# Sums of four modulation tiles split over 64 partitions each, and turned instead of multiplied by ones

## The chip, the cores and the metric

The kernel runs on one NeuronCore of a Trainium2 chip. Its engines work side by side and meet at semaphores: TensorE (PE in the profile, with its weight loads as PEld), VectorE (DVE), ScalarE (ACT), GpSimd (POOL), and SyncE (SP), which here issues the large loads. The metric is the device time of one execution in microseconds (us). Before the change it is 2256.45 us, the median of three runs between 2256.39 and 2257.4.

## The reference, cut to what matters

Two residual layers work on 256 tokens of width 2048, all in fp32. Each layer has a mixer and a feed-forward part, and each part starts with a norm whose scale and shift come from a condition vector `c`:

```
c_act = jax.nn.silu(c)
mod = (c_act @ ada_w[layer] + ada_b[layer])[:, None, :]
sh_m, sc_m, g_m, sh_f, sc_f, g_f = jnp.split(mod, 6, axis=-1)
h = rmsnorm(x, norm_mix[layer]) * (1 + sc_m) + sh_m
...
x = x + g_m * mix
h = rmsnorm(x, norm_ffn[layer]) * (1 + sc_f) + sh_f
x = x + g_f * swiglu(h, ffn_w_gate[layer], ffn_w_up[layer], ffn_w_down[layer])
```

The change concerns `sh_f` and `sc_f` of layer 0: 4096 sums over 2048 rows of `ada_w`, a vector times a matrix of 32 MB.

## The kernel before, in words

**The stream of weights.** All weight matrices are cut into 776 pieces of 256 rows by 512 columns (128 partitions by 2 by 512, 512 KB). Two pieces are a unit, so there are 388 units. SP loads a piece into `raw`, ScalarE rounds it to `whi` (line 580), VectorE forms the rest `wlo` = `raw` - `whi` (line 950), and TensorE multiplies with both: the three matmuls of lines 1406, 1407 and 1408. One unit is 24 matmuls of 512 columns. ScalarE and VectorE work two units ahead: in the iteration of unit u they make the pieces of unit u+2.

**The modulation beside it.** `ada_w` is cut into 384 tiles of 128 partitions by 1024 (512 KB). They belong to 18 groups j, listed in `ADA`. Each VectorE step adds one tile, times one value of silu(c) per partition, into `acc[:, j % 2]` (line 979; the first step of a group is the plain product of line 975). A table `ADA_PACE` says how many steps stand in the iteration of each unit, mostly two. SP loads tile a only after step a-6 has been done.

**Groups 6 to 9** (`(0, SH_F, q)`) are the four quarters of `sh_f` and `sc_f` of layer 0. Each has 16 steps. A tile holds 512 columns of shift and the same 512 of scale, for 128 of the 2048 rows, so its 16 steps leave a sum per partition, and the 128 partitions still have to be added. `reduce_cols` (line 1461) does that with eight matmuls: 128 columns of `acc` are the weights, one column of ones is the moving operand. Eight numbers per partition come out, `keep_cols` (line 997) adds `ada_b`, and `quarter_gain` (line 1022) forms the factor `gsc`. The steps of the quarters stand in the iterations of units 44 to 52, 52 to 63, 64 to 71 and 72 to 79; their reduces in units 54, 65, 73 and 81.

**The norm before the feed-forward part** lies between units 59 and 60. `norm_first` on VectorE multiplies the last output block with its gate (line 1115), adds it to `x` (line 1121), and with ScalarE forms the mean square, the root, the scaled rows `xn`; TensorE turns them (line 1498), ScalarE (line 654) and VectorE (line 1060) apply `gsc` and the shift, and VectorE makes the two parts of `h` (line 1042). Only quarter 0 is done there. Quarters 1 to 3 of `h` are made in the iterations of units 65, 73 and 81 (`F_TURNS`), each just after its reduce; units 68, 76 and 84 are the first to use them. Units 60 to 83 visit the first four column blocks of gate and up once per quarter of `h`, and ScalarE copies each unit's result out and seeds the bank of the unit after next (lines 608 and 614).

**Two other groups**, 12 and 13 of layer 1, already keep four blocks of 32 partitions apart, are turned by `turn_cols` (four transposes of 128x128, line 1498) and summed by VectorE (line 1002).

Of the kernel before, what the change touches and what calls it, by code (L numbers as in the profile page):

```python
# [10 lines left out]
ALU = mybir.AluOpType  # L11
ACT = mybir.ActivationFunctionType
AX_X = mybir.AxisListType.X

P = 128
D = 2048
S = 256
KT = D // P
# [3 lines left out]
COLS = 512  # L22
# [18 lines left out]
ADA_SLOTS = 6  # L41
ADA_COLS = 1024
SH_M, SC_M, G_M, SH_F, SC_F, G_F = range(6)
# [66 lines left out]
def chunk_frames(f, half):  # L110

    at = [{}, {}, {}]
    for i, c in enumerate(half):
# [9 lines left out]
ADA = ([(0, SH_M, q) for q in range(4)] + [(0, G_M, n) for n in range(2)]  # L123
       + [(0, SH_F, q) for q in range(4)] + [(0, G_F, n) for n in range(2)]
       + [(1, SH_M, None), (1, SH_F, None)] + [(1, w, n) for w in (G_M, G_F) for n in range(2)])
QUARTERS = 4
QUARTER_OF = {j: (k, q) for k, w in ((0, SH_M), (1, SH_F)) for q in range(4) for j in (ADA.index((0, w, q)),)}
# [3 lines left out]
STEPS = [4 * KT if j in QUADS else KT for j in range(len(ADA))]  # L131
OPS = [(j, k) for j in range(len(ADA)) for k in range(STEPS[j])]
LAST_OP = [sum(STEPS[:j + 1]) - 1 for j in range(len(ADA))]

ANGLES_AT, TRIG_AT = 3, 5
REDUCE_AT = {9: 1, 17: 2, 25: 3}
# [6 lines left out]
def halves(j):  # L143

    return 1 if j in QUARTER_OF else 2
# [55 lines left out]
RED_INDEX = {r: n for n, r in enumerate(REDUCED)}  # L201
ROWS_BEFORE = {r: sum(is_row(j) for j, n in REDUCED[:i]) for i, r in enumerate(REDUCED)}
COLS_BEFORE = {r: i - ROWS_BEFORE[r] for i, r in enumerate(REDUCED)}
# [62 lines left out]
def decoder_kernel(nc, x_in, c_col, pos, ada_w, ada_b, g_mix, g_ffn, w_in, sgu_w, sgu_b, w_out,  # L266
                   conv_in, conv_w, conv_out, ff_gate, ff_up, ff_down, g_fin, freq_in, ident_in,
                   mask_in, out):
    with ExitStack() as ctx:
        def sb(name, shape, dt=F32):  # L270
            return ctx.enter_context(nc.sbuf_tensor(name, shape, dt))
# [48 lines left out]
        ada = sb("ada", [P, ADA_SLOTS, ADA_COLS])  # L320
        acc = sb("acc", [P, 2, ADA_COLS])
# [6 lines left out]
        mod = sb("mod", [P, 12 * KT])  # L328
        adab = sb("adab", [P, 12 * KT])
        gain = sb("gain", [P, 4, KT])  # L330
        gsc = sb("gsc", [P, KT])
        silu_c = sb("silu_c", [P, 5 * KT])
        cact, quad_cact = silu_c[:, 0:KT], silu_c[:, KT:5 * KT]
        cwt = sb("cwt", [P, 3, KT])
        eps = sb("eps", [P, 2])
        ones_r = sb("ones_r", [P, P], F32R)
# [8 lines left out]
        csum = nc.alloc_sbuf_tensor_at("csum", [P, 16], F32, offset=nc.sbuf_base - 2 * HALF * 4)  # L345
# [8 lines left out]
        ps = ctx.enter_context(nc.psum_tensor("ps", [P, 8, COLS], F32))  # L354
        Q_BANK, S_BANK, P_BANK, O_BANK, ADA_BANK = 4, 5, 6, 7, 7
# [3 lines left out]
        ada_loaded = sems(" ".join(f"ada_loaded{s}" for s in range(ADA_SLOTS)))  # L359
# [5 lines left out]
        ada_step, ada_init, red_done, mod_done, row_done = sems("ada_step ada_init red_done mod_done row_done")  # L365
# [11 lines left out]
        seeded, cols_summed = sems("seeded cols_summed")  # L377
# [14 lines left out]

        def summed(engine, a):

            engine.wait_ge(ada_step, a + 1)

        def scaled(engine, k, i, blocks=4):

# [15 lines left out]
        def columns_of(v, j):  # L414

            layer, which, n = ADA[j]
            return v[:, :].rearrange("p (w f) -> p w f", f=KT)[:, which:which + 2, 4 * n:4 * n + 4]
# [157 lines left out]
        def _(sa):  # L575
# [12 lines left out]
            def row_high_part(u):  # L588

                for j, n in ADA_AT.get(u + 1, ()):  # L590
                    if is_row(j):
                        gate = GATES.index(ADA[j][:2])
                        if gate:
                            g = RES[(R_OUT, R_F0 + 8, R_CO)[gate - 1] + 7][0]
                            freed(sa, g, 1)
                        summed(sa, LAST_OP[j])
                        nc.scalar.activation(grow_high[:, row_columns(j, n)], acc[:, j % 2, COLS * n:COLS * n + COLS],
# [349 lines left out]
        def _(ve):  # L947
# [11 lines left out]
            def ada_op(a):  # L959
                j, k = OPS[a]  # L960
                layer, which, n = ADA[j]
                to, src = acc[:, j % 2, :], ada[:, a % ADA_SLOTS, :]
                c = quad_cact[:, k:k + 1] if j in QUADS else cact[:, k:k + 1]
                if k == 0 and j >= 2:
                    ve.wait_ge(red_done, RED_INDEX[j - 2, halves(j - 2) - 1] + 1)
                if k == 0 and is_row(j):
                    col = mod_column(layer, which, 8 * n)
                    nc.vector.tensor_tensor(to.rearrange("p (m q) -> p m q", m=8),
                                            ident[:, :].unsqueeze(1).to_broadcast([P, 8, P]),
                                            adab[:, col:col + 8].unsqueeze(2).to_broadcast([P, 8, P]), ALU.mult)\  # L970
                        .then_inc(ada_init, 1)
                    ve.wait_ge(ada_init, sum(is_row(i) for i in range(j)) + 1)
                ve.wait_ge(ada_loaded[a % ADA_SLOTS], 16 * (a // ADA_SLOTS + 1))
                if k == 0 and not is_row(j):
                    nc.vector.tensor_scalar(to, src, c, None, ALU.mult).then_inc(ada_step, 1)
                else:
                    if k:
                        ve.wait_ge(ada_step, a)
                    nc.vector.scalar_tensor_tensor(out=to, in0=src, scalar=c, in1=to, op0=ALU.mult, op1=ALU.add)\  # L979
                        .then_inc(ada_step, 1)  # L980

            def ada_ops(u):
                for a in range(ada_to(u - 1), ada_to(u)):
                    ada_op(a)

            def row_low_part(u):
                for j, n in ADA_AT.get(u + 1, ()):
# [6 lines left out]
            def keep_cols(j):  # L994
                ve.wait_ge(red_done, RED_INDEX[j, 0] + 1)
                of = ps[:, ADA_BANK, COLS - 8:COLS].rearrange("p (w f) -> p w f", w=2)
                nc.vector.tensor_tensor(columns_of(mod, j), of, columns_of(adab, j), ALU.add).then_inc(mod_done, 1)

            def keep_turned(j, n):

                ve.wait_ge(red_done, RED_INDEX[j, n] + 1)
                nc.vector.tensor_reduce(csum[:, :], ps[:, ADA_BANK, :].rearrange("p (m r) -> p m r", m=16), AX_X, ALU.add)\
                    .then_inc(cols_summed, 1)
                ve.wait_ge(cols_summed, COLS_BEFORE[j, n] - len(QUARTER_OF) + 1)
                nc.vector.tensor_tensor(quad_columns(mod, j, n), csum[:, :].rearrange("p (m q) -> p q m", m=4),
                                        quad_columns(adab, j, n), ALU.add)\
                    .then_inc(mod_done, 1)
                ve.wait_ge(mod_done, COLS_BEFORE[j, n] + 1)

            def keep_mod(u):  # L1010
                for j, n in ADA_AT[u]:
                    if j in QUARTER_OF:
                        keep_cols(j)
                        quarter_gain(j)
                    elif not is_row(j):
                        keep_turned(j, n)
# [219 lines left out]
            for n in range(U_SG + 2):  # L1236
                m = SCORE_AT.get(n - 1)
# [3 lines left out]
                m = SCORE_AT.get(n)  # L1241
                if m is not None:
                    ve.wait_ge(sc_done, m + 1)
                    if m >= 2:
                        ve.wait_ge(pt_done, m - 1)
                    nc.vector.scalar_tensor_tensor(out=prob[:, m % 2, :], in0=ps[:, S_BANK, 0:3 * P], scalar=SCALE,
                                                   in1=mask[:, :], op0=ALU.mult, op1=ALU.add).then_inc(sc_used, 1)
# [15 lines left out]
                if n == U_SG:  # L1263
                    ve.wait_ge(gelu_ready, 2)
                    for t in range(2):
                        ve.wait_ge(mix_done, t + 1)
                        for g in range(GROUPS):
                            cols = slice(P * g, P * g + P)
                            nc.vector.scalar_tensor_tensor(out=gated[:, t, cols], in0=ps[:, S_BANK - t, cols],
                                                           scalar=sgub[:, g:g + 1], in1=kept[:, KEPT[SG_U], t, cols],  # L1270
                                                           op0=ALU.add, op1=ALU.mult).then_inc(gated_ready, 1)
                if n == U_SG + 1:
                    for p in range(2):
                        k = HEADS + 2 * p
# [26 lines left out]
            for n in range(2, 51):  # L1301
# [14 lines left out]
                if i < 4 and step in (9, 10):  # L1316
                    b = 2 * i + step - 9
                    for d in (1, 2):
                        for m in range(2):
                            k = 2 * b + m  # L1320
                            if d == 1:
                                ve.wait_ge(tap0, 2 * b + 2)
                            else:
                                ve.wait_ge(tap1, k + 1)
                            nc.vector.scalar_tensor_tensor(
                                out=taps[:, k % 4, d:S], in0=ps[:, 4 + b % 2, S * m:S * m + S - d],
                                scalar=cwt[:, 2 - d, k:k + 1], in1=taps[:, k % 4, d:S], op0=ALU.mult, op1=ALU.add)\
# [35 lines left out]
            for i in range(6):  # L1363
                t, n = i // 3, i % 3
# [28 lines left out]
        def _(pe):  # L1393
# [63 lines left out]
            def reduce_cols(j):  # L1457
                pe.wait_ge(ones_ready, 1)
                sums = ready_sums(j, 0)
                for n in range(8):  # L1460
                    ins = nc.tensor.matmul(ps[:, ADA_BANK, COLS - 8 + n:COLS - 7 + n], sums[:, P * n:P * n + P],  # L1461
                                           ones_r[:, 0:1].bitcast(F32), start=True, stop=True)
                ins.then_inc(red_done, 1)

            def turn_cols(j, n):
                sums = ready_sums(j, n)
                for m in range(4):
                    col = COLS * n + P * m
                    ins = turn(ps[:, ADA_BANK, P * m:P * m + P], sums[:, col:col + P])
                ins.then_inc(red_done, 1)  # L1470
# [15 lines left out]
            def reduce_ada(u):  # L1486
                for j, n in ADA_AT[u]:
                    if heads_by(u):
                        pe.wait_ge(o_ready, min(HEADS, heads_by(u)))
                    if is_row(j):  # L1490
                        reduce_row(j, n)
                    elif j in QUARTER_OF:
                        reduce_cols(j)
                    else:
                        turn_cols(j, n)

# [111 lines left out]
            for n in range(U_SG + 2):  # L1608
                if n < 44:
                    v, c, k = IN_UNITS[n]  # L1610
# [9 lines left out]
                for b in QK_AT[n]:  # L1620
                    _, i, kind, p = QK_TURNS[b]
# [10 lines left out]
                m = SCORE_AT.get(n)  # L1632
                if m is not None:
                    i, j = m // 4, m % 4
# [6 lines left out]
                m = SCORE_AT.get(n - 2)  # L1641
# [39 lines left out]
            for n in range(8, 50):  # L1681
# [6 lines left out]
                if i < 4 and step in (9, 10):  # L1688
                    p = step - 9
# [106 lines left out]
```

## Time and profile before

| what | value |
|---|---|
| median of the runs | 2256.45 us |
| profiled execution | 2256.35 us, of which 2254.6 us from the first to the last instruction |
| TensorE busy | 2217.1 us, 98% |
| VectorE busy | 1619.1 us, 72% |
| ScalarE busy | 1153.6 us, 51% |
| DMA | 615.93 MB, mean 273 GB/s |
| granted TensorE clock | 0.999 |

The busy shares are means over the whole span. The page also has the span in 40 slices of 56 us, and there VectorE is at eight or nine tenths in several slices of the first third. A timeline row is a start, a length, the engine, the line, the operation, what it writes and reads; in brackets stands the idle time of the engine before it and what ended it. Rows of several instructions are merged (x2, x16).

### The profile page before, as it was taken

What the parts mean: (1) busy time and instruction counts of PE and PEld (TensorE: products, weight loads), DVE (VectorE), ACT (ScalarE), POOL (GpSimd) and SP (SyncE); (2) the same over time, 40 slices, a digit from 0 to 9 for tenths busy, and PEclk for the clock granted to TensorE, in tenths of its full rate; (3) what the DMA queues carried; (4) which work ended last, traced back from release to release, by engine and by line L of the source; (5) the groups of instructions that cost most, each with busy time, mean ns of one, the idle gap of its engine ahead of it and who ended that gap; (6) DMA issues with size and microseconds to landing.
All of it is one profiled execution on the core that took longest, in us unless ns stands there. A gap on an engine that the chain in (4) does not pass through costs nothing.

```text
span 2254.6 us, 26661 instructions
## 1 busy us (share of the span) xinstructions
PE 2217.1 (98%) x10085; PEld 1837.8 (82%) x10085; DVE 1619.1 (72%) x1620; ACT 1153.6 (51%) x1541; POOL 103.3 (5%) x71
## 2 busy tenths in 40 slices
PE   5999999999999999999999999999999999999998
PEld 4888888888888888888888888888888888888887
DVE  6888899788887777777778878877555454545455
ACT  5788775687644344444474444456444433344443
POOL 0003201000000100000100000010000010000010
PEclk9999999999999999999999999999999999999999
DMA  9999779798888888888868888877766666656664
GB/s 369 356 368 349 274 275 346 295 361 319 305 316 298 308 309 307 301 297 304 305 242 298 308 296 302 302 251 259 243 207 190 188 193 189 201 182 193 191 191 140
DMA packets 170320, 615.93 MB, mean 273 GB/s; under 512 B 19792, under 2 KB 20176, under 8 KB 169808
## 3 DMA queue, kind: packets, MB, share of 16 engines
q1 hardware_dynamic: 168752, 613.53, 78.4%
q8 instruction: 80, 1.31, 0.2%
q10 hardware_dynamic: 1440, 0.69, 0.1%
q14 instruction: 48, 0.39, 0.0%
HBM read 612.05 MB, written 2.10 MB: 272 GB/s over the span
## 4 chain that ended last, share of the span: by engine, by line
PE 98%; DVE 1%; DMA 1%; ACT 0%; issue 0%; SPq 0%; ACTq 0%; DVEq 0%
PE ps L1406 31%; PE ps L1408 31%; PE ps L1407 31%; PE ps L1498 2%; DMA ada<-ada_w 1%; PE ps L1461 1%; DVE acc L979 1%; PE ps L1639 0%; PE ps L1588 0%; PE ps L1476 0%; PE ps L1477 0%; PE ps L1638 0%; PE ps L1590 0%; DVE hf L1060 0%; PE ps L1658 0%
## 5 line engine op out<-in xcount | busy, mean ns | idle before, releaser
L950 DVE TENSOR_TENSOR wlo<-raw,whi 128x1024 fp32r<-128x1024 f32 x776 | 937.7, 1236 | 287.2 <-ACT whi L580 285.2
L580 ACT ACTIVATE whi<-raw 128x1024 fp32r<-128x1024 f32 x776 | 805.2, 1058 | 600.3 <-PE ps L1408 489.1
L1406 PE MATMUL ps<-whi,h 128*128 128x512 f32 x2144 | 841.1, 392 | 3.4 <-DVE h L1042 1.9
L1408 PE MATMUL ps<-whi,h 128*128 128x512 f32 x2144 | 835.2, 390 | 0.0
L1407 PE MATMUL ps<-wlo,h 128*128 128x512 f32 x2144 | 834.8, 389 | 0.0
L979 DVE SCALAR_TENSOR_TENSOR acc<-ada,silu_c,acc 128x1024 f32<-128x1024 f32 x374 | 494.2, 1321 | 19.9 <-DMA ada<-ada_w 7.2
L1406 PEld LDWEIGHTS ps<-whi,h 128*128 128x128 f32 x2144 | 402.5, 188 | 89.1 <-issue 6.0
L1408 PEld LDWEIGHTS ps<-whi,h 128*128 128x128 f32 x2144 | 402.4, 188 | 84.8
L1407 PEld LDWEIGHTS ps<-wlo,h 128*128 128x128 f32 x2144 | 402.7, 188 | 81.9
L1406 PE MATMUL ps<-whi,act 128*128 128x512 f32 x704 | 274.3, 390 | 0.0
L1408 PE MATMUL ps<-whi,act 128*128 128x512 f32 x704 | 273.9, 389 | 0.0
L1407 PE MATMUL ps<-wlo,act 128*128 128x512 f32 x704 | 273.9, 389 | 0.0
L553 POOL TENSOR_TENSOR x<-x,tmp 128x512 f32<-128x512 f32 x40 | 70.0, 1751 | 1902.1 <-DVE tmp L1115 1902.1
L1408 PEld LDWEIGHTS ps<-whi,act 128*128 128x128 f32 x704 | 132.1, 188 | 27.7
L1406 PEld LDWEIGHTS ps<-whi,act 128*128 128x128 f32 x704 | 132.1, 188 | 27.3
L1407 PEld LDWEIGHTS ps<-wlo,act 128*128 128x128 f32 x704 | 132.2, 188 | 27.0
L1406 PE MATMUL ps<-whi,mixed 128*128 128x512 f32 x256 | 100.5, 393 | 0.0
L1408 PE MATMUL ps<-whi,mixed 128*128 128x512 f32 x256 | 99.8, 390 | 0.0
L1407 PE MATMUL ps<-wlo,mixed 128*128 128x512 f32 x256 | 99.7, 389 | 0.0
L1115 DVE TENSOR_TENSOR tmp<-ps,grow 128x512 f32<-128x512 f32 x48 | 33.0, 690 | 91.6 <-PE ps L1408 91.6
L1157 DVE TENSOR_TENSOR prod<-ps,silu 128x512 f32<-128x512 f32 x44 | 30.0, 690 | 78.7 <-PE ps L1408 78.7
L608 ACT ACTIVATE silu<-ps 128x512 f32<-128x512 f32 x44 | 26.1, 597 | 111.4 <-PE ps L1408 111.4
(136 smaller groups left out, 952.5 us busy)
## 6 DMA issues: line engine op xcount, KB each, us to landing
ada<-ada_w SPq DMA_DIRECT2D x384, 512.0 KB, 6.3
raw<-ff_gate SPq DMA_DIRECT2D x176, 512.0 KB, 4.3
raw<-ff_up SPq DMA_DIRECT2D x176, 512.0 KB, 4.4
raw<-ff_down SPq DMA_DIRECT2D x176, 512.0 KB, 4.2
raw<-conv_in SPq DMA_DIRECT2D x96, 512.0 KB, 4.3
raw<-w_in SPq DMA_DIRECT2D x88, 512.0 KB, 5.4
raw<-w_out SPq DMA_DIRECT2D x32, 512.0 KB, 4.6
raw<-conv_out SPq DMA_DIRECT2D x32, 512.0 KB, 4.6
```

The lines of the kernel that those rows point to most:

```text
L553: nc.gpsimd.tensor_tensor(xs, xs, tmp[:, r % 2, :], ALU.add).then_inc(x_pool, 1)
L580: nc.scalar.activation(whi[v % HIGH][:, :, :], raw[:, v % RAW], ACT.Copy).then_inc(hi_ready, 1)
L608: nc.scalar.activation(dst, ps[:, acc_bank(g, t), :], func).then_inc(acc_free[acc_bank(g, t)], 1)
L950: nc.vector.tensor_tensor(wlo[:, v % RAW], raw[:, v % RAW], whi[v % HIGH][:, :, :].bitcast(F32), ALU.subtract).then_inc(lo_ready, 1)
L979: nc.vector.scalar_tensor_tensor(out=to, in0=src, scalar=c, in1=to, op0=ALU.mult, op1=ALU.add)\
L1115: nc.vector.tensor_tensor(tmp[:, r % 2, :], ps[:, acc_bank(g, t), :], grow[:, COLS * n:COLS * n + COLS], ALU.mult).then_inc(acc_free[acc_b ...
L1157: nc.vector.tensor_tensor(prod[:, t, :], ps[:, acc_bank(g, t), :], silu[:, t, :], ALU.mult).then_inc(acc_free[acc_bank(g, t)], 1)
L1406: nc.tensor.matmul(to, high, whi[v % HIGH][:, k, :], start=begin, stop=False, skip_group_check=on)
L1407: nc.tensor.matmul(to, high, wlo[:, v % RAW, k, :], start=False, stop=False, skip_group_check=on)
L1408: ins = nc.tensor.matmul(to, low, whi[v % HIGH][:, k, :], start=False, stop=end, skip_group_check=on)
L1461: ins = nc.tensor.matmul(ps[:, ADA_BANK, COLS - 8 + n:COLS - 7 + n], sums[:, P * n:P * n + P], ones_r[:, 0:1].bitcast(F32), start=True, st ...
L1498: return nc.tensor.transpose(to, src, ident[:, :])
```

## The change

The tiles of groups 6 to 9 are laid out anew on the host. Partitions 0 to 63 of a tile now hold shift, partitions 64 to 127 scale, and the 1024 columns are two halves of 512: the first half belongs to 64 of the tile's 128 rows of `ada_w`, the second to the other 64. The bytes per tile are the same. A step is then two VectorE instructions of 512 columns, each with its own column of silu(c), both into the same 512 columns of `acc` (`split_op`). What remains of a group is 128x512 instead of 128x1024. TensorE turns its four blocks of 128x128 with `turn_cols`, and VectorE sums 64 numbers at a time (`keep_split`), before it adds `ada_b`. `ada_step` counts two per split step, so all its waits go through `SUMS_TO`. `silu_c` grows by 32 columns.

```diff
+SPLIT = [j for j in QUARTER_OF if ADA[j][1] == SH_F]
+SUMS_TO = [sum(2 if j in SPLIT else 1 for j, k in OPS[:a + 1]) for a in range(len(OPS))]
...
-            engine.wait_ge(ada_step, a + 1)
+            engine.wait_ge(ada_step, SUMS_TO[a])
...
+            def split_op(a):
+
+                j, k = OPS[a]
+                to = acc[:, j % 2, 0:COLS]
+                if k == 0:
+                    ve.wait_ge(red_done, RED_INDEX[j - 2, halves(j - 2) - 1] + 1)
+                ve.wait_ge(ada_loaded[a % ADA_SLOTS], 16 * (a // ADA_SLOTS + 1))
+                for half in range(2):
+                    src, c = ada[:, a % ADA_SLOTS, COLS * half:COLS * half + COLS], pair_cact[:, 2 * k + half:2 * k + half + 1]
+                    if k == 0 and half == 0:
+                        nc.vector.tensor_scalar(to, src, c, None, ALU.mult).then_inc(ada_step, 1)
+                    else:
+                        ve.wait_ge(ada_step, SUMS_TO[a] - 2 + half)
+                        nc.vector.scalar_tensor_tensor(out=to, in0=src, scalar=c, in1=to, op0=ALU.mult, op1=ALU.add)\
+                            .then_inc(ada_step, 1)
...
+            def keep_split(j):
+
+                ve.wait_ge(red_done, RED_INDEX[j, 0] + 1)
+                nc.vector.tensor_reduce(csum[:, 0:8], ps[:, ADA_BANK, :].rearrange("p (m r) -> p m r", m=8), AX_X, ALU.add)\
+                    .then_inc(cols_summed, 1)
+                ve.wait_ge(cols_summed, COLS_BEFORE[j, 0] - QUARTERS + 1)
+                nc.vector.tensor_tensor(columns_of(mod, j), csum[:, 0:8].rearrange("p (m w) -> p w m", m=4), columns_of(adab, j),
+                                        ALU.add).then_inc(mod_done, 1)
...
                     if j in QUARTER_OF:
-                        keep_cols(j)
+                        keep_split(j)
                         quarter_gain(j)
...
                     elif j in QUARTER_OF:
-                        reduce_cols(j)
+                        turn_cols(j, 0)
...
+        if (layer, which) == (0, SH_F):
+            w = w.reshape(KT, 2, P // 2, 6, D)[:, :, :, which:which + 2, COLS * n:COLS * n + COLS]
+            return np.transpose(w, (0, 3, 2, 1, 4)).reshape(KT, P, ADA_COLS)
```

On TensorE the order is the same but for one row per quarter. Here is the place after unit 53, where quarter 0 is reduced; before:

```order
1414 L1408 MATMUL ps<-whi,mixed 128x512
1415 L1461 MATMUL ps<-ones_r,acc 128x1 x8
1416 L1406 MATMUL ps<-whi,mixed 128x512
```

and now:

```order
1414 L1438 MATMUL ps<-whi,mixed 128x512
1415 L1528 MATMUL ps<-ident,acc 128x128 x4
1416 L1436 MATMUL ps<-whi,mixed 128x512
```

Eight matmuls have become four transposes; nothing else has moved. (`ps` is PSUM, `mixed` the input of the output projection.)

On VectorE this is the same stretch, from the last step of quarter 0 to the steps behind its reduce; before:

```order
221 L979 SCALAR_TENSOR_TENSOR acc<-ada,silu_c,acc 128x1024
222 L975 TENSOR_SCALAR acc<-ada,silu_c 128x1024
223 L950 TENSOR_TENSOR wlo<-raw,whi 128x1024 x2
224 L979 SCALAR_TENSOR_TENSOR acc<-ada,silu_c,acc 128x1024 x2
225 L950 TENSOR_TENSOR wlo<-raw,whi 128x1024 x2
226 L997 TENSOR_TENSOR mod<-ps,adab 128x2x4
227 L1022 SCALAR_TENSOR_TENSOR gsc<-mod,gain 128x4
228 L979 SCALAR_TENSOR_TENSOR acc<-ada,silu_c,acc 128x1024 x2
```

and now:

```order
222 L997 SCALAR_TENSOR_TENSOR acc<-ada,silu_c,acc 128x512 x2
223 L994 TENSOR_SCALAR acc<-ada,silu_c 128x512
224 L997 SCALAR_TENSOR_TENSOR acc<-ada,silu_c,acc 128x512
225 L952 TENSOR_TENSOR wlo<-raw,whi 128x1024 x2
226 L997 SCALAR_TENSOR_TENSOR acc<-ada,silu_c,acc 128x512 x4
227 L952 TENSOR_TENSOR wlo<-raw,whi 128x1024 x2
228 L1034 TENSOR_REDUCE csum<-ps 128x8
229 L1037 TENSOR_TENSOR mod<-csum,adab 128x2x4
230 L1052 SCALAR_TENSOR_TENSOR gsc<-mod,gain 128x4
231 L997 SCALAR_TENSOR_TENSOR acc<-ada,silu_c,acc 128x512 x4
```

Each step has become two instructions of half the width at the same place, and a reduce stands ahead of the addition of `ada_b`. The order of ScalarE, GpSimd and SP is unchanged.

## Rows read from the trace of the kernel before

**Rows 1.** The page: the chain that ended last, by engine.

```profile
PE 98%; DVE 1%; DMA 1%; ACT 0%; issue 0%; SPq 0%; ACTq 0%; DVEq 0%
```

**Rows 2.** Busy time in a stretch: PE, PEld, DVE, ACT, POOL, clock, DMA share, GB/s.

```profile
320.00:400.00 80.00, 80.00 (x381) 66.96 (x380) 77.19 (x79) 39.60 (x56) 10.57 (x6) 1.00 0.87 316
```

**Rows 3.** DVE groups from 320 to 401 us: busy, mean ns, idle before.

```profile
L979 DVE SCALAR_TENSOR_TENSOR acc<-ada,silu_c,acc 128x1024 f32<-128x1024 f32 x26 | 36.4, 1401 | 1.3
...
L1115 DVE TENSOR_TENSOR tmp<-ps,grow 128x512 f32<-128x512 f32 x6 | 4.0, 686 | 1.3 <-PE ps L1408 1.3
...
L1186 DVE TENSOR_TENSOR mixed<-ps,mixed 128x256 fp32r<-128x256 f32 x4 | 1.7, 422 | 0.2
```

**Rows 4.** PE timeline at the reduce of quarter 0.

```profile
377.27 1.84 PE L1461 MATMUL ps<-ones_r,acc 128*128 128x1 f32 x16
378.97 0.49 PE L1406 MATMUL ps<-whi,mixed 128*128 128x512 f32 x1
```

**Rows 5.** PE timeline at a reduce by four transposes (layer 1).

```profile
965.34 0.60 PE L1498 MATMUL ps<-ident,acc 128*128 128x128 f32 x4
965.69 0.48 PE L1406 MATMUL ps<-whi,h 128*128 128x512 f32 x1
```

**Rows 6.** DVE groups of the whole span, forms apart: 512 columns.

```profile
L1002 DVE TENSOR_REDUCE csum<-ps 128x16 f32<-128x512 f32 x4 | 2.8, 688 | 1.7 <-PE ps L1498 1.7
...
L1372 DVE TENSOR_SCALAR final<-final,rstd 128x512 f32<-128x512 f32 x4 | 1.8, 482 | 0.0
...
L1374 DVE SCALAR_TENSOR_TENSOR final<-x,rstd,gfin 128x512 f32<-128x512 f32 x2 | 1.5, 748 | 0.0
```

**Rows 7.** DVE timeline around unit 54.

```profile
368.38 2.35 DVE L950 TENSOR_TENSOR wlo<-raw,whi 128x1024 fp32r<-128x1024 f32 x2
...
371.84 0.74 DVE L975 TENSOR_SCALAR acc<-ada,silu_c 128x1024 f32<-128x1024 f32 x1
...
379.63 0.16 DVE L997 TENSOR_TENSOR mod<-ps,adab 128x8 f32<-128x8 f32 x1
```

**Rows 8.** PE timeline: first matmul of unit 54.

```profile
371.83 0.39 PE L1406 MATMUL ps<-whi,mixed 128*128 128x512 f32 x1
```

**Rows 9.** DVE timeline at the norm before unit 60.

```profile
401.16 0.69 DVE L1115 TENSOR_TENSOR tmp<-ps,grow 128x512 f32<-128x512 f32 x1
401.88 0.69 DVE L1121 TENSOR_TENSOR x<-x,tmp 128x512 f32<-128x512 f32 x1
...
406.69 0.76 DVE L1042 TENSOR_TENSOR h<-hf,h 128x256 fp32r<-128x256 f32 x2
```

**Rows 10.** PE timeline there: last matmul of the first tokens, first of unit 60.

```profile
400.65 0.39 PE L1408 MATMUL ps<-whi,mixed 128*128 128x512 f32 x1
...
407.21 0.47 PE L1406 MATMUL ps<-whi,h 128*128 128x512 f32 x1 [0.26 <-issue]
```

**Rows 11.** DVE timeline, feed-forward part: `wlo` of units 69, 71, 72, 77.

```profile
456.72 2.35 DVE L950 TENSOR_TENSOR wlo<-raw,whi 128x1024 fp32r<-128x1024 f32 x2
...
468.11 1.23 DVE L950 TENSOR_TENSOR wlo<-raw,whi 128x1024 fp32r<-128x1024 f32 x1 [0.46 <-ACT whi L580]
...
473.55 1.23 DVE L950 TENSOR_TENSOR wlo<-raw,whi 128x1024 fp32r<-128x1024 f32 x1 [0.49 <-ACT whi L580]
...
503.05 2.35 DVE L950 TENSOR_TENSOR wlo<-raw,whi 128x1024 fp32r<-128x1024 f32 x2
```

**Rows 12.** PE timeline: first matmuls of units 69, 71 and 77.

```profile
460.17 0.39 PE L1406 MATMUL ps<-whi,h 128*128 128x512 f32 x1
...
471.05 0.39 PE L1406 MATMUL ps<-whi,h 128*128 128x512 f32 x1
...
506.41 0.39 PE L1406 MATMUL ps<-whi,h 128*128 128x512 f32 x1
```

**Rows 13.** ACT timeline: shift and gain of quarter 1 applied.

```profile
444.51 2.90 ACT L654 ACTIVATE hf<-ps,mod,gsc 128x128 f32<-128x128 f32 x8 [1.62 <-DVE gsc L1022]
```

**Rows 14.** PE timeline: its first matmuls, after a long idle time.

```profile
25.46 5.36 PE L1483 MATMUL ps<-ones_r 128*128 128x512 f32 x12 [25.46 <-DMA sgub<-sgu_b]
```

More of the change, by code:

```diff
@@ L331, in decoder_kernel @@
         gsc = sb("gsc", [P, KT])
-        silu_c = sb("silu_c", [P, 5 * KT])
-        cact, quad_cact = silu_c[:, 0:KT], silu_c[:, KT:5 * KT]
+        silu_c = sb("silu_c", [P, 7 * KT])
+        cact, quad_cact, pair_cact = silu_c[:, 0:KT], silu_c[:, KT:5 * KT], silu_c[:, 5 * KT:7 * KT]
         cwt = sb("cwt", [P, 3, KT])
@@ L977, in ada_op @@
                     if k:
-                        ve.wait_ge(ada_step, a)
+                        ve.wait_ge(ada_step, SUMS_TO[a] - 1)
                     nc.vector.scalar_tensor_tensor(out=to, in0=src, scalar=c, in1=to, op0=ALU.mult, op1=ALU.add)\
                         .then_inc(ada_step, 1)
+            def split_op(a):
[12 more added lines that the diff above has]
+                            .then_inc(ada_step, 1)
             def ada_ops(u):
                 for a in range(ada_to(u - 1), ada_to(u)):
-                    ada_op(a)
+                    if OPS[a][0] in SPLIT:
+                        split_op(a)
+                    else:
+                        ada_op(a)
             def row_low_part(u):
@@ L1003, in keep_turned @@
                     .then_inc(cols_summed, 1)
-                ve.wait_ge(cols_summed, COLS_BEFORE[j, n] - len(QUARTER_OF) + 1)
+                ve.wait_ge(cols_summed, COLS_BEFORE[j, n] - QUARTERS + 1)
                 nc.vector.tensor_tensor(quad_columns(mod, j, n), csum[:, :].rearrange("p (m q) -> p q m", m=4),
@@ L1759, in modulation, with steps @@
             return np.swapaxes(w, 1, 2).reshape(4 * KT, P, ADA_COLS)
+        if (layer, which) == (0, SH_F):
+            w = w.reshape(KT, 2, P // 2, 6, D)[:, :, :, which:which + 2, COLS * n:COLS * n + COLS]
+            return np.transpose(w, (0, 3, 2, 1, 4)).reshape(KT, P, ADA_COLS)
         w = w.reshape(KT, P, 6, D)
-        if (layer, which) in ((0, SH_M), (0, SH_F)):
+        if (layer, which) == (0, SH_M):
             return w[:, :, which:which + 2, COLS * n:COLS * n + COLS].reshape(KT, P, ADA_COLS)
         return w[:, :, which, ADA_COLS * n:ADA_COLS * n + ADA_COLS]
+    def steps(parts):
+        return np.tile(a["c"][0].reshape(parts * KT, P // parts).T, (parts, 1))
     arrays = {
         "x_in": a["x"][0],
-        "c_col": np.concatenate([columns(a["c"][0]), np.tile(a["c"][0].reshape(4 * KT, P // 4).T, (4, 1))], axis=1),
+        "c_col": np.concatenate([columns(a["c"][0]), steps(4), steps(2)], axis=1),
         "pos": a["positions"][0].reshape(2, P).T,
```

## The prediction

> **What bounds the kernel now.** I read the chain of waits first. TensorE is 98% of it [rows 1], so over the whole run TensorE time saved is time saved, and work on VectorE costs nothing as long as its results come before TensorE asks for them. That has to be read per stage, so the busy time by stretches came second. From 320 to 400 us, which is the output projection with the steps of quarters 0 and 1 beside it, VectorE is busy 77.19 of 80 us [rows 2]. The VectorE groups of that stretch say what the other 2.8 us are: 1.3 us lie between dependent steps, 1.3 us are waits for TensorE at line 1115, 0.2 us are waits at line 1186 [rows 3]. So VectorE runs without slack for 80 us, and the reader should see in the timelines how far ahead it is. At unit 54 the first `wlo` piece is done at 369.6 (the first of the two that start at 368.38 [rows 7]) and TensorE takes it up at 371.83 [rows 8]: 2.2 us ahead. At the norm before unit 60 nothing is left. The product with the gate starts on VectorE at 401.16 without a wait [rows 9], the matmul that it needs ends at 400.65 + 0.39 = 401.04 [rows 10]. From there VectorE, ScalarE and TensorE alternate until the parts of `h` are made at 406.69 to 407.45, of which the first allows the matmul at 407.21 [rows 9, 10]. TensorE waited there 0.26 us already. Lateness of VectorE at 401 us is therefore passed on whole.
>
> **TensorE: what is saved.** The eight matmuls (16 records) take from 377.27 to 378.97, 1.70 us, until the next matmul starts [rows 4]. Four transposes take from 965.34 to 965.69, 0.35 us [rows 5]. The saving is 1.35 us per quarter, 5.4 us for four, if TensorE is what bounds at each place.
>
> **VectorE: what is added.** A 1024-column step lasts 1.28 us. (The mean of 1.40 in rows 3 holds three that GpSimd's additions stretched to 2.3 us; they have the same neighbours after the change, and I leave them.) A `scalar_tensor_tensor` of 512 columns with a pointer scalar lasts 0.748 us [rows 6]. Between two dependent instructions with one wait lie 0.03 us (401.16 + 0.69 to 401.88 [rows 9]). The second half of a step has one wait, and the first keeps the one before it as it is. A step becomes 0.75 + 0.03 + 0.75 = 1.52 us, +0.24 us. The first step of a quarter is 0.74 us [rows 7] and becomes 0.48 [rows 6] + 0.03 + 0.75, +0.51 us. The reduce adds 0.69 us [rows 6] and a gap of 0.03 ahead of a small addition as long as the old 0.16 us [rows 7]: +0.73 us with its slightly longer form. Bounds for the step: +0.03 if the length went by columns alone, and +0.31 if the second half had the 0.10 us gap that the 13 pairs of steps show (1.3 us, rows 3). I take +0.24, since the 512-column row is the same operation with the same kind of operands. The whole added work is 60 x 0.24 + 4 x 0.51 + 4 x 0.73 = 19.4 us against 5.4 us on TensorE.
>
> A rule of the Trainium skill speaks about this price. "VectorE: DVE Perf Modes", section "The TRN2 errata", says that an operation from SBUF pays a fixed cost per instruction, 58 cycles in its table, and adds that this is too low. With 58 cycles (0.06 us) a step would cost 0.09 us more, and the 25 plain steps before the norm 2.3 us instead of the 6.0 reckoned below. The rows disagree with the table's figure: 1.28 against 0.75 us for twice the columns leaves 0.22 us that do not shrink, and the measurement decides.
>
> **Up to the norm (320 to 401 us).** 27 steps lie there: 16 of quarter 0 and 11 of quarter 1, two of them first steps. They add 25 x 0.24 + 2 x 0.51 = 7.0 us, the reduce of quarter 0 adds 0.73: 7.7 us. VectorE's idle time is used up first: 1.3 + 0.2 us [rows 3], and 0.08 us each for the four instructions that would then start, as others do, before the one ahead of them has ended: 1.8 us. VectorE arrives 5.9 us late. At unit 54 15 steps make 3.9 us less 1.0 absorbed, against 2.2 us of lead: TensorE stalls 0.8 us. At unit 58 it is later by about 1.6 us. Neither adds to the total, since the norm's chain hangs on VectorE. Queued behind the late instructions on VectorE are the `wlo` pieces and the gate product; ScalarE's squares and roots wait for these, TensorE for all. The 1.35 us of quarter 0 are swallowed as well. **Term: +5.9 us** (bounds, from the bounds of the step: with 25 x 0.03 and about 0.3 per first step +0.3; with 25 x 0.31 +7.8).
>
> **Units 60 to 84.** Here VectorE has some slack. Its period in a plain unit is 5.44 us (468.11 to 473.55) with a wait of 0.49 us [rows 11]; two steps add 0.48, so with the overlap of 0.08 only 0.1 us per unit remains to catch up with. After each reduce there is a chain: `gsc` (+0.73 us), for which ScalarE waits even now [rows 13], then its eight activations, its copies and its `whi`, then `wlo`.
> Quarter 1: `wlo` of unit 69 is done at 457.94 [rows 11], needed at 460.17 [rows 12], 2.2 us. After the change: less 0.73, less 0.48 for the steps of one unit, less 1.35 because TensorE comes earlier, is a stall of 0.36 us.
> Quarter 2: the lead in steady units was 3.4 us (`wlo` of unit 71 at 467.65, matmul at 471.05 [rows 11, 12]), less 0.48 it is 2.9; VectorE enters these units with none of it, gains 0.1 per unit and more where the first step leaves idle time, and reaches the reduce of unit 73 still some 2.1 us late. Unit 77 has 503.05 + 1.22 to 506.41, 2.1 us [rows 11, 12], less 2.1 + 0.73 + 0.48 + 1.35: a stall of 2.5 us.
> Quarter 3: the split steps end at unit 79, some 1 us of lateness is left, and unit 85, with 2.8 us, loses 0.9.
> Stalls 3.8 us, savings 3 x 1.35 = 4.0 us. **Term: -0.2 us** (bounds -4.0 without any stall, +2 if the 0.31 price makes VectorE slower than TensorE's unit).
>
> The larger load of `c` (448 instead of 320 bytes a partition) and its activation lie at the start, where VectorE waits for the tiles anyway: nothing. SP holds back tile a until step a-6 is done and a late VectorE delays those loads and the pieces queued behind them, but no more than VectorE itself is late, so they are not late for it: nothing.
>
> **Sum.** 5.9 - 0.2 = +5.7 us on the profiled execution's 2256.35 us (span 2254.6 and 1.75 around it), which is 0.1 below the median: 2262.0 us.
>
> **The rivals.**
> A, the sum above: 2262.0 us, own range 2259.5 to 2264.5.
> B, the clock: TensorE would stand idle for about 4.4 us before its turn of `xn` (its last matmuls ahead of it end 1.5 us later than now, the turn comes 5.9 later). After the idle time at the start its first 12 matmuls of 512 columns took 5.36 us [rows 14], while 12 at the usual pace of 0.23 us take 2.7. If this stop does the same once, +2.6 us: 2264.6. Against it: the stop is a sixth of that at the start. The Trainium skill ("TensorE: Matmul & The Clock Gate", Part 1) has TensorE fall from 2.4 to 1.2 GHz when it idles and rise again after sustained work, which is this mechanism; no stop of 4 us in the middle of the run is in this trace.
> C, the other side: VectorE's lateness is hidden and TensorE's saving stands. The place is 401.16 us; it decides whether VectorE gets there before 401.04 plus what TensorE's own chain allows. It needs the halves to cost almost only their columns (+0.3 at the norm instead of 5.9) and the lead of 2.1 to 2.2 us in units 69 and 77 to suffice. All 5.4 us saved give 2251.0, and with the loss of 0.3 and of quarter 0's 1.35 it is 2252.6. For it speaks that TensorE is 98% of the chain; against it the 0.748 us row.
> D, the norm is late as reckoned, but the later quarters keep their whole saving, since each stall reckoned there is a difference of leads of 2 us: +5.9 - 4.0 = 2258.3 us.
>
> **How the numbers follow.** A 0.55, B 0.13, C 0.10, D 0.22. This kernel's time can be told from no change at about 0.2%, 4.5 us: below 2252.0 is faster, above 2261.0 slower. Slower: B with 0.13, A for its part above 2261.0 (about 0.7 of it, 0.39) and 0.03 of D, 0.55 in all. Faster: most of C, 0.07. The rest, 0.38, is within. The range reaches down past D towards the dearer end of C, 2255.0, and up past B to the high bounds of both terms (+7.8 and +2 is 2266.3): 2255.0 to 2266.5.
>
> **What the profile after would show.** The steps: 128x512 with a mean near 0.75 us and pairs of 1.52 us. The reduces on TensorE: 0.35 us to the next matmul. The 80 us before the norm: VectorE without a wait at line 1115, TensorE with a short wait for `wlo` at units 54 and 58, and one wait of 4 to 5 us before the turn of `xn`, with the first matmul of unit 60 at about 413 instead of 407.21. Units 69, 70, 77, 78: TensorE waits for `wlo`, 3 to 4 us in all. I am wrong if the pairs are shorter than 1.4 us, or if unit 60 starts before 410 us.

## The result

The changed kernel takes 2264.27 us (median of 6 runs, 2263.81 to 2265.47) against 2256.56 us before (6 runs, 2256.28 to 2257.84). The ratio is 1.0033, with a 95% interval from 1.0023 to 1.0043: slower by 7.7 us. Forecast were 2262.0 us and a range of 2255.0 to 2266.5. The profiled execution has a span of 2262.1 us, 7.5 more than before.

### The profile page after: what moved, and what is told of

Same layout as the page of the kernel before. It is cut to its first block, busy times and chain, and to the rows that moved or that the text cites. A ratio compares the mean times of both kernels' runs of the same rounds, so it can differ in the third digit from the quotient of the medians.

```text
span 2262.1 us, 26633 instructions
## 1 busy us (share of the span) xinstructions
PE 2216.9 (98%) x10037; PEld 1833.0 (81%) x10037; DVE 1636.7 (72%) x1688; ACT 1153.4 (51%) x1541; POOL 103.5 (5%) x71
## 4 chain that ended last, share of the span: by engine, by line
PE 90%; DVE 6%; issue 1%; ACT 1%; DMA 1%; ACTq 0%; SPq 0%; DVEq 0%
PE ps L1436 29%; PE ps L1438 29%; PE ps L1437 29%; DVE acc L997 3%; PE ps L1528 2%; DVE wlo L952 2%; DMA ada<-ada_w 1%; DVE acc L981 1%; PE ps L1491 0%; ACT whi L582 0%; ACT hf L656 0%; DVE tmp L1145 0%; PE ps L1669 0%; PE ps L1506 0%; PE ps L1507 0%
## 5 line engine op out<-in xcount | busy, mean ns | idle before, releaser
L981 DVE SCALAR_TENSOR_TENSOR acc<-ada,silu_c,acc 128x1024 f32<-128x1024 f32 x314 | 414.1, 1319 | 16.9 <-DMA ada<-ada_w 7.2
L997 DVE SCALAR_TENSOR_TENSOR acc<-ada,silu_c,acc 128x512 f32<-128x512 f32 x124 | 96.1, 775 | 5.4
```

## The profile after

The chain by engine, which answers to [rows 1]:

```profile
PE 90%; DVE 6%; issue 1%; ACT 1%; DMA 1%; ACTq 0%; SPq 0%; DVEq 0%
```

VectorE now stands in it with 6% where it had 1%. The instructions themselves, by line (ns minimum/median/maximum, first and last start):

```profile
L997 DVE SCALAR_TENSOR_TENSOR acc<-ada,silu_c,acc x124: 739/752/1783, 321.8 to 539.0; 128x512 f32<-128x512 f32 x124
...
L994 DVE TENSOR_SCALAR acc<-ada,silu_c x4: 480/482/482, 321.3 to 494.5; 128x512 f32<-128x512 f32 x4
...
L1034 DVE TENSOR_REDUCE csum<-ps x4: 682/683/684, 384.4 to 546.7; 128x8 f32<-128x512 f32 x4
```

The median of the half step is 0.752 us where [rows 6] had 0.748, the first step 0.482 and the reduce 0.683, as reckoned. The maximum of 1783 ns matters below. On TensorE the reduce of quarter 0, which answers to [rows 4]:

```profile
378.74 0.60 PE L1528 MATMUL ps<-ident,acc 128*128 128x128 f32 x4
379.10 0.47 PE L1436 MATMUL ps<-whi,mixed 128*128 128x512 f32 x1
```

0.36 us to the next matmul instead of 1.70: the saving is there. The busy time by stretches (columns as in [rows 2]) shows where it went:

```profile
320.00:400.00 80.00, 77.13 (x355) 63.02 (x354) 78.04 (x100) 39.81 (x57) 10.59 (x6) 0.99 0.87 317
400.00:420.00 20.00, 17.16 (x72) 13.01 (x72) 17.11 (x28) 7.45 (x15) 0.00 (x0) 0.94 0.39 132
```

Up to 400 us VectorE is busy 78.04 of 80 us and TensorE now waits. VectorE's way to the norm, which answers to [rows 9]:

```profile
389.65 1.28 DVE L1145 TENSOR_TENSOR tmp<-ps,grow 128x512 f32<-128x512 f32 x2
390.85 1.94 DVE L952 TENSOR_TENSOR wlo<-raw,whi 128x1024 fp32r<-128x1024 f32 x1
392.71 4.20 DVE L997 SCALAR_TENSOR_TENSOR acc<-ada,silu_c,acc 128x512 f32<-128x512 f32 x4
...
408.70 0.68 DVE L1145 TENSOR_TENSOR tmp<-ps,grow 128x512 f32<-128x512 f32 x1
409.42 0.69 DVE L1151 TENSOR_TENSOR x<-x,tmp 128x512 f32<-128x512 f32 x1
...
414.18 0.76 DVE L1072 TENSOR_TENSOR h<-hf,h 128x256 fp32r<-128x256 f32 x2
```

The waits at line 1115 are gone (the pair at 389.65 runs together), and the gate product starts at 408.70 instead of 401.16: 7.5 us later, of which 0.2 us were there before the first split step. TensorE in the same stretch ([rows 8, 10] before):

```profile
373.14 0.50 PE L1436 MATMUL ps<-whi,mixed 128*128 128x512 f32 x1 [0.60 <-DVE wlo L952]
```

```profile
398.11 0.50 PE L1436 MATMUL ps<-whi,mixed 128*128 128x512 f32 x1 [2.23 <-DVE wlo L952]
...
399.35 0.63 PE L1437 MATMUL ps<-wlo,mixed 128*128 128x512 f32 x1
399.77 0.63 PE L1438 MATMUL ps<-whi,mixed 128*128 128x512 f32 x1
...
402.32 0.39 PE L1438 MATMUL ps<-whi,mixed 128*128 128x512 f32 x1
403.47 0.50 PE L1436 MATMUL ps<-whi,mixed 128*128 128x512 f32 x1 [0.76 <-DVE wlo L952]
...
412.39 0.66 PE L1528 MATMUL ps<-ident,xn 128*128 128x128 f32 x4 [1.80 <-ACT xn L643]
...
414.71 0.47 PE L1436 MATMUL ps<-whi,h 128*128 128x512 f32 x1 [0.28 <-issue]
```

It waits for `wlo` at unit 54 and at both pieces of unit 58, then for `xn`, and starts unit 60 at 414.71 instead of 407.21. After the stop at 398 eight matmuls come about 0.42 us apart instead of 0.23. The granted clock of these stretches fell with them (columns as before):

```profile
394.00:398.00 4.00, 1.88 (x9) 1.20 (x7) 3.83 (x6) 3.97 (x6) 0.00 (x0) 1.00 0.87 323
398.00:402.00 4.00, 3.89 (x11) 3.07 (x12) 3.83 (x6) 0.11 (x1) 0.00 (x0) 0.61 0.23 88
402.00:404.00 2.00, 1.24 (x5) 0.72 (x4) 2.00 (x3) 0.00 (x0) 0.00 (x0) 0.93 0.00 0
```

A clock of 0.61 over 4 us is some three quarters of them at 1.2 GHz and the rest at 2.4. It costs nothing here: right behind the slow matmuls TensorE waits another 0.76 us for VectorE, and VectorE, which sets the time, waits for nobody from there to the gate product. In the feed-forward part TensorE waits for `wlo` again, at both pieces of unit 76 and at the second of unit 84:

```profile
507.21 0.47 PE L1436 MATMUL ps<-whi,h 128*128 128x512 f32 x1 [0.69 <-DVE wlo L952]
509.94 0.50 PE L1436 MATMUL ps<-whi,h 128*128 128x512 f32 x1 [1.09 <-DVE wlo L952]
...
556.41 0.50 PE L1436 MATMUL ps<-whi,h 128*128 128x512 f32 x1 [1.05 <-DVE wlo L952]
```

## The experiments

Seven more kernels ran, the first four on one chip and the last three on another. Unit 50 starts anywhere between 349.5 and 350.6 us in their traces, so the two stretches that matter are read inside each trace, from the first matmul of one unit to that of another (timeline of TensorE). The times and ratios are against the kernel before on the same chip, 2256.89 and 2256.80 us.

| kernel | us | ratio (95%) | unit 50 to 60 | unit 60 to 95 |
|---|---|---|---|---|
| before | 2256.56 | | 57.7 | 204.4 |
| the change | 2264.27 | 1.0033 (1.0023 to 1.0043) | 65.0 | 204.9 |
| halves only | 2263.14 | 1.0028 (1.0018 to 1.0038) | 63.8 | 204.4 |
| turn only | 2254.19 | 0.9989 (0.9980 to 0.9998) | 58.4 | 201.2 |
| quarter 0 only | 2260.58 | 1.0016 (1.0006 to 1.0025) | 62.0 | 204.4 |
| quarters 2, 3 only | 2256.33 | 0.9996 (0.9987 to 1.0005) | 57.6 | 204.2 |
| change, GpSimd cut | 2258.64 | 1.0007 (0.9998 to 1.0017) | 59.7 | 204.9 |
| before, GpSimd cut | 2256.90 | 1.0000 (0.9991 to 1.0009) | 57.7 | 204.4 |
| eight turns | 2255.04 | 0.9992 (0.9983 to 1.0000) | 57.7 | 202.8 |

The two columns do not make up the whole span. Between the first matmul of unit 95 and that of the last unit the four kernels with the new layout (the change, quarter 0 only, quarters 2 and 3 only, and the change with GpSimd cut) are 0.5 to 0.6 us faster than the kernel before, the others at most 0.1. No run separates the cause.

**Halves only.** The kernel before with nothing but the doubled instructions:

```diff
+                for half in range(2):
+                    cols = slice(COLS * half, COLS * half + COLS)
+                    to, src, c = acc[:, j % 2, cols], ada[:, a % ADA_SLOTS, cols], cact[:, k:k + 1]
```

> The kernel before, with only one thing changed: each step of the four quarters is two VectorE instructions of 512 columns (same columns, same layout, same scalar), and the eight matmuls with ones stay. Theory 1 (VectorE comes late to the norm because every instruction has a fixed price): VectorE adds 25 x 0.24 + 2 x 0.5 = 7 us until the norm, less 1.8 us of idle time, plus about 1.3 us because two wlo pieces now meet GpSimd's additions: unit 60 starts 6.5 us later than before, no TensorE saving, no stall in units 69 and 77 (lead 2.2 and 2.1 us less 0.48): 2263.0 us. Theory 2 (the late part is the new reduce on VectorE and the longer way to gsc): nothing of that is here, so within 1 us of before, 2256.5 us.

Measured 2263.14 us, +6.25, and 6.0 us more between units 50 and 60, nothing after. Theory 2, which blames the reduce and the longer way to `gsc`, falls: without either, 6.0 of the 7.3 us lost at the norm are there.

**Turn only.** The other half of the change, on undivided steps:

```diff
                     elif j in QUARTER_OF:
-                        reduce_cols(j)
+                        turn_cols(j, 0)
```

> The kernel before with its undivided steps, but with the reduce of the changed kernel: four transposes, a VectorE reduce over 64 columns, the addition. It turns only half of the sums, so it leaves out half of the addition over partitions. Theory 1: TensorE saves 4 x 1.35 us; quarter 0's share is lost at the norm, where VectorE is 0.73 us later less 0.5 us of idle time, and the leads of 2.2 and 2.1 us less 0.73 and 1.35 just suffice: -4.0 + 0.2 = 2252.7 us. Theory 2: the reduce is what makes it late, each quarter loses about what it saves or more: 2256 to 2262 us.

Measured 2254.19 us, 2.7 less than before; expected were 2252.7. From unit 60 to 95 it gains 3.1 us: the 4.0 of three quarters less two short waits for `wlo`. Up to unit 60 it loses 0.7 us and not 0.2: TensorE, which is 1.35 us earlier, only waits at the turn of `xn`.

```profile
405.95 0.65 PE L1507 MATMUL ps<-ident,xn 128*128 128x128 f32 x4 [1.33 <-ACT xn L641]
```

VectorE used up its idle time as expected (the two products run together, where the second had waited 0.44 us), but the `wlo` behind them now takes 1.94 us:

```profile
384.74 1.28 DVE L1124 TENSOR_TENSOR tmp<-ps,grow 128x512 f32<-128x512 f32 x2
385.94 1.94 DVE L950 TENSOR_TENSOR wlo<-raw,whi 128x1024 fp32r<-128x1024 f32 x1
```

In the kernel before it took 1.41 us:

```profile
385.36 1.41 DVE L950 TENSOR_TENSOR wlo<-raw,whi 128x1024 fp32r<-128x1024 f32 x1
```

So 0.5 us gained were given back at once; the reason follows below with GpSimd. The sign agrees with theory 1 and contradicts theory 2.

**Quarter 0 only.**

```diff
-SPLIT = [j for j in QUARTER_OF if ADA[j][1] == SH_F]
+SPLIT = [j for j in QUARTER_OF if ADA[j][1] == SH_F and ADA[j][2] in (0,)]
```

> Only quarter 0 is split and turned; quarters 1 to 3 as before. Theory 1: 15 x 0.24 + 0.51 + 0.73 = 4.8 us of added VectorE work before the norm, less 1.8 us idle time, plus about 1.0 us of contention with GpSimd: +4.0 us at unit 60 and nothing after it: 2260.5 us. If the cost lay in units 60 to 84 (theory 3: the steady loop there has too little slack), this would be within 0.5 us of before.

Measured 2260.58 us, and 4.2 us more between units 50 and 60, with 204.4 us after it. 16 of the 27 steps and the reduce of quarter 0 make 4.2 of the 7.3 us.

**Quarters 2 and 3 only.** The same line with `in (2, 3)`.

> Only quarters 2 and 3 are split and turned, so nothing is added before the norm. Theory 1: unit 60 starts when it did before; TensorE saves 2 x 1.35 us and stalls about 1.2 us at unit 77 and 0.9 us at unit 85: 2255.9 us. Theory 3 (the loss lies in units 60 to 84): slower than before, 2258 us or more.

Measured 2256.33 us, and the interval holds 1: no difference that can be told. The norm is where it was before (57.6 us). Behind it the 2.7 us saved on TensorE come back as waits at units 76 and 84; here is the second, of 1.10 us:

```profile
548.16 0.50 PE L1437 MATMUL ps<-whi,h 128*128 128x512 f32 x1 [1.10 <-DVE wlo L953]
```

What is left between units 60 and 95 is 0.1 us. Theory 3 falls, since nothing is lost there; but the split steps and the longer way to `gsc` eat nearly the whole saving even where VectorE has some slack.

**GpSimd cut, in both kernels.** The maximum of 1783 ns above suggests a second cost. In `residual` on GpSimd:

```diff
-                nc.gpsimd.tensor_tensor(xs, xs, tmp[:, r % 2, :], ALU.add).then_inc(x_pool, 1)
+                w = 8 if r < 8 else COLS
+                nc.gpsimd.tensor_tensor(xs[:, 0:w], xs[:, 0:w], tmp[:, r % 2, 0:w], ALU.add).then_inc(x_pool, 1)
```

> The changed kernel, with GpSimd's six additions to x in the output projection cut to 8 of 512 columns (so most of the mixer's residual add is left out there). Theory 1 with contention: in the changed kernel six VectorE instructions beside these additions are longer than their kind, by 0.79, 1.03, 0.72, 1.02, 0.72 and 1.02 us, 5.3 us together; all six come back to their usual length, the gate product before unit 60 starts 5.3 us earlier than in the changed kernel, and it takes 2259.0 us. Rival: their length has another cause (late tiles, PSUM), they stay long and the time stays at 2264.3 us.

> The kernel before with the same cut of GpSimd's six additions. Theory 1 with contention: five stretched VectorE instructions (0.7, 1.0, 1.0, 0.2, 1.0 us, 3.9 us) come back to length, so VectorE has some 4 us of lead at the norm, where TensorE then bounds: unit 60 starts at most 0.1 us earlier, 2256.7 us. Then the difference of the changed kernel to it is 2.3 us instead of 7.5. Rival: nothing changes in either kernel and the difference stays 7.5 us.

Measured 2258.64 and 2256.90 us: the difference between the two kernels falls from 7.7 to 1.7 us (2.3 expected), and in the changed kernel unit 50 to 60 falls from 65.0 to 59.7 us, 5.3 less as expected. The kernel before gains nothing by the cut (57.7 us both times): there VectorE only waits longer for TensorE. In the trace of the changed kernel with the cut, the stretched instructions have their usual length:

```profile
358.48 1.22 DVE L953 TENSOR_TENSOR wlo<-raw,whi 128x1024 fp32r<-128x1024 f32 x1
359.61 4.82 DVE L998 SCALAR_TENSOR_TENSOR acc<-ada,silu_c,acc 128x512 f32<-128x512 f32 x6
...
366.68 1.22 DVE L953 TENSOR_TENSOR wlo<-raw,whi 128x1024 fp32r<-128x1024 f32 x1
```

In the changed kernel itself the same three took 2.01, 5.86 and 1.94 us:

```profile
357.49 2.01 DVE L952 TENSOR_TENSOR wlo<-raw,whi 128x1024 fp32r<-128x1024 f32 x1
359.42 5.86 DVE L997 SCALAR_TENSOR_TENSOR acc<-ada,silu_c,acc 128x512 f32<-128x512 f32 x6
...
367.53 1.94 DVE L952 TENSOR_TENSOR wlo<-raw,whi 128x1024 fp32r<-128x1024 f32 x1
```

And beside the first two of them GpSimd:

```profile
357.12 3.54 POOL L555 TENSOR_TENSOR x<-x,tmp 128x512 f32<-128x512 f32 x2 [106.69 <-DVE tmp L1145]
```

In the kernel before, the first of these `wlo` keeps its 1.22 us, because the two gate products were apart by the wait at 355.18 and so were the additions that they release:

```profile
354.49 1.29 POOL L553 TENSOR_TENSOR x<-x,tmp 128x512 f32<-128x512 f32 x1 [104.29 <-DVE tmp L1115]
355.95 2.22 POOL L553 TENSOR_TENSOR x<-x,tmp 128x512 f32<-128x512 f32 x1 [0.17 <-DVE tmp L1115]
```

```profile
355.79 1.22 DVE L950 TENSOR_TENSOR wlo<-raw,whi 128x1024 fp32r<-128x1024 f32 x1
```

Once VectorE is late it does not wait between the products, both additions are released back to back, and the `wlo` behind them starts while GpSimd is at work. The stretches add up to 5.3 us in the changed kernel and 4.0 before. The Trainium skill says of this ("SBUF — State Buffer", section "SBUF: two separate sides") that a VectorE instruction with two SBUF inputs and a GpSimd instruction that reads SBUF take turns, each holding the shared ports for its whole length. The traces agree: the `wlo` and the steps have two SBUF inputs and are stretched, the products of line 1145, which read PSUM, keep their 0.68 us. GpSimd pays too. In the changed kernel with the cut, the second addition has only 8 columns, yet it lasts until the `wlo` of 358.48 is done at 359.70; the first, beside a product, takes 0.21 us:

```profile
358.11 0.21 POOL L556 TENSOR_TENSOR x<-x,tmp 128x8 f32<-128x8 f32 x1 [106.72 <-DVE tmp L1146]
358.64 1.11 POOL L556 TENSOR_TENSOR x<-x,tmp 128x8 f32<-128x8 f32 x1 [0.33 <-DVE tmp L1146]
```

**Eight turns.** The experiments point to a version without doubled steps and with nothing added ahead of the norm: quarters 1 to 3 keep layout and steps and are turned in eight transposes, into two PSUM banks (the one that the norm leaves unused, and bank 7), and one reduce sums 128 numbers at a time.

```diff
+SPARE = {j: {1: 4, 2: 6, 3: 5}[q] for j, (k, q) in QUARTER_OF.items() if k and q}
...
+                nc.vector.tensor_reduce(csum[:, 0:8].rearrange("p (w m) -> p w m", w=2),
+                                        ps[:, bank:ADA_BANK + 1:ADA_BANK - bank, :].rearrange("p w (m r) -> p w m r", m=4), AX_X, ALU.add)\
...
+                for m in range(8):
+                    ins = turn(ps[:, (SPARE[j], ADA_BANK)[m // 4], P * (m % 4):P * (m % 4) + P], sums[:, P * m:P * m + P])
```

> A version that keeps the undivided steps and the old layout and computes everything: quarters 1 to 3 are turned in eight transposes into two PSUM banks, and one VectorE reduce over 1024 columns sums 128 numbers at a time; quarter 0 keeps its matmuls with ones. Theory 1: nothing is added before the norm; TensorE saves 1.79 - 0.88 = 0.9 us per quarter; gsc comes 1.26 us later, and leads of 2.2, 2.1 and 2.8 us less 1.26 and 0.9 just suffice: -2.7 + 0.3 = 2254.4 us. Rival: each quarter's later gsc costs what the transposes save: 2256.5 us or more.

Measured 2255.04 us, 1.8 less than before on the same chip, ratio 0.9992 with an interval that ends at 1.0000; expected were 2254.4. Unit 60 to 95 takes 202.8 us, 1.6 less. It is the fastest complete version here, by a margin about as large as the measurement's. The reduce takes 1.22 us, and TensorE waits 0.22 us at unit 68 and 0.34 at unit 76, one unit earlier than I had looked:

```profile
456.43 0.50 PE L1419 MATMUL ps<-whi,h 128*128 128x512 f32 x1 [0.22 <-DVE wlo L952]
```

## Why the prediction was right, and where its numbers were off

**The mechanism held.** VectorE has no slack ahead of the norm at unit 60, splitting an instruction costs time although its columns stay the same, and lateness there is passed on whole (the gate product and unit 60 both come 7.5 us later): halves only shows the price, quarter 0 only its share, quarters 2 and 3 only that no loss remains when nothing is added ahead of the norm.

**Prices.** +1.35 us per reduce on TensorE (measured 1.34), +0.24 us per step (0.752 + 0.03 + 0.752 less 1.28 is 0.25), +0.51 per first step (0.53) and +0.73 per reduce all stood in the trace as reckoned, within 0.02 us.

**The norm term was 5.9 us and measured 7.3.** The step that failed is the sentence on the stretched instructions, that "they have the same neighbours after the change, and I leave them". They had not: 5.3 us of stretching instead of 4.0, because one `wlo` more is stretched, by 0.79 us, and another by 0.72 instead of 0.19. With these 1.3 us the term is 7.2.

**The term of units 60 to 84 was -0.2 us and measured +0.5** (204.9 against 204.4). Each stop costs TensorE a little more than its wait: the second matmul behind it comes after 0.34 us instead of 0.23. With that, the stops by quarter are 0.55, 2.5 and 1.3 us where 0.36, 2.5 and 0.9 were reckoned, 4.4 us in all against 3.8, and they lie in units 68, 76 and 84 (0.2 us each in 69 and 77) where I had put them into 69, 77 and 85. I had looked at the first piece of the second unit after the chain. The second piece of the unit before it has less lead: in the kernel before, its `wlo` was ready 1.87, 1.79 and 2.40 us ahead at units 68, 76 and 84, against 2.23, 2.15 and 2.76 for the pieces that I took. Less the 4.0 saved, this makes +0.3 us; the other 0.2 is spread over differences of under 0.05 us each, whose cause stays open.

**Rival B, the clock,** came true as an event and not as a price. The clock fell behind the stop of 2.23 us at unit 58 and not at the turn of `xn`, in a stretch where VectorE set the time. Halves only did the same behind a wait of 2.31 us, at a granted clock of 0.50, while a wait of 1.80 us in quarter 0 only left it at 1.00:

```profile
404.00:407.00 3.00, 3.00 (x9) 2.35 (x8) 2.83 (x5) 0.00 (x0) 0.00 (x0) 0.50 0.00 0
```

```profile
401.00:405.00 4.00, 3.62 (x16) 2.99 (x17) 3.90 (x5) 0.00 (x0) 0.00 (x0) 1.00 0.00 0
```

Its 2264.6 us lies nearer to the measured 2264.27 than the 2262.0 of the sum, but by accident: VectorE's lateness makes those 2.3 us, not the clock. That the idle turn would be 4.4 us was wrong too: the slow matmuls and the late unit 58 used up most of it, 1.80 us were left. The Trainium skill ("TensorE: Matmul & The Clock Gate", Part 1) has the same two levels, 1.2 and 2.4 GHz, and this trace shows both in one run, in matmuls 0.42 and 0.23 us apart.

**Rival C** needed halves that cost only their columns; 0.752 us refutes it. **Rival D** needed the later quarters to keep their saving; they kept nothing. In the profiled executions the span grew by 7.5 us and not by 5.7: the sum fell 1.4 us short at the norm and 0.7 in units 60 to 95, unit 50 starts 0.2 us later, and 0.6 us are gained behind unit 95. The median of the runs lies 2.3 us above the forecast; the other 0.5 us is by how much the profiled execution lies below it.

## What to carry to other kernels

An engine that is hardly in the chain of waits (1% here) can still be the one without slack in one stage; before adding instructions to it, read its busy time in that stage and its lead at the stage's last handover. Splitting an instruction of 1.28 us into halves costs 0.25 us each time. The 27 split steps ahead of the norm, with what they brought along, cost 7.3 us there, more than four savings of 1.35 us on the bounding engine could give back. Where an instruction's length depends on what runs beside it, a shift in time changes its price even if its order does not.

## What was unexpected of the hardware

Two GpSimd additions released back to back take 3.54 us beside VectorE's work and stretch a 128x1024 subtraction from 1.22 to 1.94 or 2.01 us and a 128x512 step from 0.75 to 1.77 us. The 1.02 us on the step is nearly the same as it was on the step of twice the width (1.03 to 1.05). TensorE's granted clock dropped after a wait of 2.23 us that followed a shorter one, and stayed down for eight matmuls at 0.42 us, although TensorE was busy again; it did so after 2.31 us in another kernel and did not after 1.80 us in a third.
